# First activations and first weights through one DMA queue, normalised input from the first unit on, and equal blocks in the second token group

### What does this kernel compute?

```python
h = rmsnorm(x, g_mix)                       # x * rsqrt(mean(x*x) + EPS) * g_mix
z = jnp.einsum('btd,dc->btc', h, w_in)      # 1024 -> 2560
b_gate, c_gate, v, glu_val, glu_gate = jnp.split(z, 5, axis=-1)
u_b = glu_val * jax.nn.sigmoid(glu_gate)    # first computed here
conv_a, new_a = causal_dwconv(c_gate * v, hist_a, conv_a_w)
conv_b, new_b = causal_dwconv(u_b, hist_b, conv_b_w)      # width 31
y_b = silu(layernorm(conv_b + bias)); y_a = b_gate * conv_a
x = x + concat(y_a, y_b) @ w_out
h2 = rmsnorm(x, g_ffn)
x = x + (silu(h2 @ w_gate) * (h2 @ w_up)) @ w_down
y = rmsnorm(x, g_final)
```

### What was edited?

The first group's x goes through the same GpSimd queue as the weights, in halves of a block (1024, 1536 and 1536 elements per partition), interleaved with slabs 0 to 3. Slab 0 comes in two halves, slab 1 whole. SyncE's queue brings only the parameters at first, and waits with mask, conv weights and history until all of the first group's x is in. The two units on x times gain, and all that belonged to them, go. The first group's units run in another order, the statistics of block 0 come ahead of all units, and `apply_h` of blocks 1 and 2 stands behind units 2 and 5. `root` asks for its ScalarE table ahead of its waits. The second group's blocks are 384, 384 and 384 columns.

```diff
-BMAX = 448
+BMAX = 384
-    (224, 288, 0, [(0, 448), (448, 896), (896, 1152)]),
+    (224, 288, 0, [(0, 384), (384, 768), (768, 1152)]),
-RAW = [(0, 0), (1, 0)]
...
-        return RAW + [(0, 1), (1, 1), (2, 0), (2, 1), (3, 0), (3, 1)] + [(j, 2) for j in range(4)]
+        return [(0, 0), (1, 0), (2, 0), (0, 1), (1, 1), (2, 1), (3, 0), (3, 1)] + [(j, 2) for j in range(4)]
 # TensorE, unit()
-                    if n == 1:
+                    if n == 0:
                         w.wait_ge(*after("slab_half"))
-                    w.wait_ge(*after("slab_in", n))
+                    else:
+                        w.wait_ge(*after("slab_in", n))
...
+                    if n == 0 and kc == 4:
+                        w.wait_ge(*after("slab_in", 0))
 # TensorE, order
+            stat(0, "n1", 0)
-                    if g == 0 and i in (0, 1, 6):
-                        stat(0, "n1", min(i, 2))
+                    if g == 0 and i in (1, 5):
+                        stat(0, "n1", 1 if i == 1 else 2)
 # ScalarE
             def root(g, which, bi, dst):
+                table("natural_log_exp_and_others")
                 w.wait_ge(*after("stat", g, which, 7, bi))
...
-                table("natural_log_exp_and_others")
...
-                    if g == 0 and i == 2:
+                    if g == 0 and i == 1:
                         for dc in range(4, 8):
                             square(0, "n1", dc, 1)
+                    if g == 0 and i == 2:
                         root(0, "n1", 1, bcr)
                         table("sigmoid_and_others")
-                    if g == 0 and i == 6:
+                    if g == 0 and i == 4:
                         for dc in range(8):
                             square(0, "n1", dc, 2)
-                    if g == 0 and i == 7:
+                    if g == 0 and i == 5:
                         root(0, "n1", 2, bcr)
 # VectorE
-                apply_gain(0, dc)
+                apply_h(0, "n1", 0, dc)
...
-                    if raw(g, j, bi):
-                        scale_gate(g, j, bi)
                     glu(g, j, bi)
-                    if g == 0 and i == 1:
-                        for b in range(2):
-                            for dc in range(8):
-                                apply_h(0, "n1", b, dc)
-                    if g == 0 and i == 6:
+                    if g == 0 and i == 2:
+                        for dc in range(8):
+                            apply_h(0, "n1", 1, dc)
+                    if g == 0 and i == 5:
                         for dc in range(8):
                             apply_h(0, "n1", 2, dc)
 # GpSimd's queue
+            def load_first_x(bi, h):
+                n0, n1 = GROUPS[0][3][bi]
+                at, n = BLOCK_AT[0, bi], n1 - n0
+                name = "x_in0_%d" % (2 * bi + h)
+                e.dma_start(out=row(xin, 0, bi, 4 * h, 4), in_=x_d[:, at + 4 * h * n:at + 4 * (h + 1) * n]).then_inc(
+                    sem[name], hit(name, ("x_in", 0, 2 * bi + h), by=16))
...
-            for k in range(4):
-                ends = [("slab_in", 0)] if k == 3 else []
-                e.dma_start(out=wsl[:, 0, 512 * k:512 * k + 512], in_=w8_d[0][:, 512 * k:512 * k + 512]).then_inc(
-                    sem["slab_in0"], hit("slab_in0", *ends, by=16))
-            for k, name, ev in ((0, "slab_half", ("slab_half",)), (1, "slab_in1", ("slab_in", 1))):
-                e.dma_start(out=wsl[:, 1, 1024 * k:1024 * k + 1024], in_=w8_d[1][:, 1024 * k:1024 * k + 1024]).then_inc(
+            for k, name, ev in ((0, "slab_half", ("slab_half",)), (1, "slab_in0", ("slab_in", 0))):
+                load_first_x(0, k)
+                e.dma_start(out=wsl[:, 0, 1024 * k:1024 * k + 1024], in_=w8_d[0][:, 1024 * k:1024 * k + 1024]).then_inc(
                     sem[name], hit(name, ev, by=16))
-            w.wait_ge(*after("x_in", 0, 4))
-            for n in range(2, NSLOT):
-                load_slab(n)
+            load_slab(1)
+            for h in range(2):
+                load_first_x(1, h)
+            load_slab(2)
+            for h in range(2):
+                load_first_x(2, h)
+            load_slab(3)
 # SyncE's queue
-            load_x(0)
+            w.wait_ge(*after("x_in", 0, 5))
```

More of the change, by code:

```diff
@@ L105 @@
     _at += P * (_N + _S)
-RAW = [(0, 0), (1, 0)]
-def raw(g, j, bi):
-    return g == 0 and (j, bi) in RAW
 def glu_units(g):
     if g == 0:
-        return RAW + [(0, 1), (1, 1), (2, 0), (2, 1), (3, 0), (3, 1)] + [(j, 2) for j in range(4)]
+        return [(0, 0), (1, 0), (2, 0), (0, 1), (1, 1), (2, 1), (3, 0), (3, 1)] + [(j, 2) for j in range(4)]
     return [(j, 0) for j in range(4)] + [(j, bi) for j in range(4) for bi in range(1, NB)]
@@ L182 @@
     + ["sum_done"]
-    + ["xg_done", "gs_done", "sr_done", "slab_half"]
+    + ["slab_half"]
     + ["par_in", "wc_in", "mask_in", "hist_a_in", "hist_b_out", "nap_out", "nas_out"]
@@ L286, in x_load @@
         def x_load(g, bi, dc):
-            if g == 0:
-                return dc // 2 if bi == 0 else 2 + 2 * bi + dc // 4
             return 2 * bi + dc // 4
@@ L408, in glu @@
                 hs = lambda bi, kc: row(hT, g, bi, kc)
-                if raw(g, j, bi):
-                    h1 = lambda bi, kc: ("xg", bi, kc)
-                    hs = lambda bi, kc: row(cbuf, g, bi, kc)
                 unit(slab_glu(g, j), 0, 8, hs, g, "val", (g, j), bi, "val_free", h1)
-                unit(slab_glu(g, j), 1, 8, hs, g, "gate", (g, j), bi, "gs" if raw(g, j, bi) else "sig", h1, free=(bi == NB - 1))
+                unit(slab_glu(g, j), 1, 8, hs, g, "gate", (g, j), bi, "sig", h1, free=(bi == NB - 1))
+            stat(0, "n1", 0)
             for g in range(NG):
@@ L605, in act_program @@
                         table("sigmoid_and_others")
[L606 to L614, removed]
+                    w.wait_ge(*after("gate", g, j, bi))
+                    t = tmp_buffer("sig", g, j, bi)
+                    e.activation(tmp[:, t, 0:n1 - n0], ps[:, bank_of["gate", g, j, bi], 0:n1 - n0], AF.Sigmoid).then_inc(
                         sem["sig_done"], hit("sig_done", ("sig", g, j, bi)))
@@ L708, in build_conv_weights @@
                 e.tensor_tensor(*conv_weight_operands(j, q), ALU.mult).then_inc(sem["wq_done"], hit("wq_done", ("cw", g, j, q)))
[L710 to L725, removed]
             def glu(g, j, bi):
@@ L729, in glu @@
                 w.wait_ge(*after("sig", g, j, bi))
[L730 to L734, removed]
                 w.wait_ge(*after("val", g, j, bi))
@@ L1125, in load_x @@
             def load_x(g):
-                i = 0
                 for bi, (n0, n1) in enumerate(GROUPS[g][3]):
                     at, n = BLOCK_AT[g, bi], n1 - n0
[L1130 to L1141, removed]
+                    for b in under(g, bi):
+                        w.wait_ge(*after("fu", g - 1, 1, 10, b))
+                    for h in range(2):
+                        i = 2 * bi + h
                         name = "x_in%d_%d" % (g, i)
-                        e.dma_start(out=row(xin, g, bi, d0, step), in_=x_d[:, at + d0 * n:at + (d0 + step) * n]).then_inc(
+                        e.dma_start(out=row(xin, g, bi, 4 * h, 4), in_=x_d[:, at + 4 * h * n:at + 4 * (h + 1) * n]).then_inc(
                             sem[name], hit(name, ("x_in", g, i), by=16))
-                        i += 1
             def load_residual(g):
```

### What did one profiled run look like?

The page is one execution under the profiler, slowest core; times in us unless marked ns, Lnnn a source line. Parts: engine busy times, 40 slices in busy tenths (PEclk is TensorE's granted clock), DMA queues, the critical chain, the costliest instruction groups (busy, mean ns, idle before and its releaser), DMA issues.

```text
span 868.8 us, 14180 instructions; the slowest of 8 cores (861.9 to 868.8 us)
## 1 busy us (share of the span) xinstructions
PE 831.4 (96%) x4920; PEld 798.3 (92%) x4920; DVE 376.7 (43%) x701; ACT 245.5 (28%) x493; POOL 141.6 (16%) x196
## 2 busy tenths in 40 slices
PE   3799999999999999999999899999999999999995
PEld 3589999999999999999999899999999999999994
DVE  1436868761222321222767668873222222222227
ACT  3342335531110011125552226542111001111232
POOL 2002100620000100004500100360000000000243
PEclk9689999999999999999999999999999999999998
DMA  7519736654434544359529874442442454342505
GB/s 219 189 41 321 173 112 195 198 189 146 146 100 134 179 147 146 131 146 306 163 74 338 253 195 157 182 149 97 144 131 68 134 161 132 128 143 71 201 0 219
DMA packets 34437, 138.03 MB, mean 159 GB/s; under 512 B 4016, under 2 KB 14704, under 8 KB 25392
## 3 DMA queue, kind: packets, MB, share of 16 engines
q0 software_dynamic: 17920, 100.21, 36.0%
q1 hardware_dynamic: 16160, 36.38, 13.6%
q10 hardware_dynamic: 288, 0.52, 0.2%
HBM read 118.88 MB, written 10.03 MB: 148 GB/s over the span
## 4 chain that ended last, share of the span: by engine, by line
PE 91%; DMA 4%; DVE 2%; issue 1%; ACT 1%; SPq 0%; POOL 0%; DVEq 0%; ACTq 0%; POOLq 0%
PE ps L355 77%; PE ps L374 6%; PE ps L390 5%; DMA cbuf<-yfT 2%; DMA wsl<-w 2%; PE ps L338 2%; DVE X L695 1%; PE ps L403 0%; PE ps L399 0%; ACT L479 0%; SPq L1179 0%; ACT sq L501 0%; POOL wsl L1070 0%; ACT bcr L522 0%; ACT bcr L525 0%
## 5 line engine op out<-in xcount | busy, mean ns | idle before, releaser
L355 PE MATMUL ps<-hT,wsl 128*128 128x256 f32 (+2 forms) x2944 | 501.4, 331 | 5.1 <-DVE hT L688 4.2
L355 PEld LDWEIGHTS ps<-hT,wsl 128*128 128x128 f32 x2944 | 479.2, 191 | 24.7 <-issue 9.4
L355 PE MATMUL ps<-yfT,wsl 128*128 128x384 f32 (+2 forms) x1176 | 194.6, 325 | 1.1 <-DMA wsl<-w 1.1
L355 PEld LDWEIGHTS ps<-yfT,wsl 128*128 128x128 f32 x1176 | 187.6, 189 | 6.3 <-issue 1.6
L857 DVE TENSOR_TENSOR yfT<-ps,tmp 128x256 fp32r<-128x256 f32 (+2 forms) x132 | 70.6, 536 | 262.2 <-PE ps L355 259.8
L653 ACT ACTIVATE tmp<-ps 128x256 f32<-128x256 f32 (+2 forms) x132 | 62.2, 474 | 361.0 <-PE ps L355 360.9
L1021 POOL DMA_DIRECT2D wsl<-w x68 | 37.9, 558 | 488.2 <-PE ps L355 472.9
L863 DVE TENSOR_TENSOR X<-X,ps 128x256 f32<-128x256 f32 (+2 forms) x96 | 50.5, 531 | 109.3 <-PE ps L355 81.1
L501 ACT ACTIVATE sq<-X 128x256 fp32r<-128x256 f32 (+2 forms) x96 | 46.9, 505 | 73.0 <-DVE X L863 52.2
L1058 POOL TENSOR_TENSOR cvp<-cvp,sq 128x256 f32<-128x256 f32 (+2 forms) x48 | 49.4, 1037 | 28.5 <-ACT sq L501 26.0
L1021 POOL DMA_DIRECT2D wsl<-wd x28 | 14.9, 531 | 171.6 <-PE ps L355 171.6
(11 more groups left out here) (65 smaller groups left out, 439.9 us busy)
## 6 DMA issues: line engine op xcount, KB each, us to landing
wsl<-w POOLq DMA_DIRECT2D x68, 1024.0 KB, 6.2
wsl<-wd POOLq DMA_DIRECT2D x28, 704.0 KB, 4.8
xin<-xT SPq DMA_DIRECT2D x4, 896.0 KB, 12.4
X<-xT SPq DMA_DIRECT2D x4, 896.0 KB, 6.5
yT<-X SPq DMA_DIRECT2D x8, 448.0 KB, 2.7
xin<-xT SPq DMA_DIRECT2D x4, 768.0 KB, 6.2
X<-xT SPq DMA_DIRECT2D x4, 768.0 KB, 10.4
yT<-X SPq DMA_DIRECT2D x4, 768.0 KB, 18.2
```

What stands on the lines that cost most here:

```text
L355: mm = e.matmul(ps[:, k, 0:n1 - n0], weights[:, (kc * mw + m) * 128:(kc * mw + m + 1) * 128], src(bi, kc), start=(kc == 0), stop=(kc == kc ...
```

### How fast was the old version?

| | |
|---|---|
| time, median of 3 runs | 869.25 us (868.02 to 887.67) |
| profiled execution, its own time | 870.33 us |
| its span on the slowest core (core 6) | 868.8 us |
| spans of the 8 cores | 861.9 to 868.8 us |
| mean granted TensorE clock of the cores | 0.982 to 0.989 |
| TensorE busy, share of the span | 831.4 us, 96% |
| VectorE, ScalarE, GpSimd busy | 376.7, 245.5, 141.6 us |
| HBM read and written | 118.88 MB, 10.03 MB |

### What did the forecast say?

TensorE was taken to bound the kernel. Unit nine ending near 47.5 us, plus 2.5 us clock losses, gave 50 against 60.26: a 10 us gain, equal blocks nothing, tail +0.5 us; 859 us predicted, range 853 to 864.

### Faster or slower?

Run time went down by 1.2%.

The changed kernel takes 858.39 us (median of 4 runs, 857.91 to 874.34) against 869.45 us for the kernel before on the same chip: ratio 0.9876, 95% interval 0.9854 to 0.9899. The profiled execution took 858.79 us; its spans are 851.9 to 857.1 us, with a mean granted clock of 0.986 to 0.992. In some executions (the 874.34 here) the cores of one die had a lower granted clock and took longer, and they are left out of the times in the table of the experiments, but on the chip of four of the experiments cores 0 to 3 ran so in every execution (0.94 to 0.96, cores 4 to 7 mostly 0.97), so that these four are also compared on cores 4 to 7 alone.

The account below looks back on a forecast made before the run.

Parts of the forecast that it names:

- TensorE bounds the kernel, so the change pays only where it shortens TensorE's ramp.: Whole kernel: only a shorter first stage, up to the ninth glu unit's end at 60.26 us, can gain; 10 us expected.
- Second group: 540 against 549 ns per weight tile: Second group's matmuls: three of 384 columns take 540 ns, 448, 448 and 256 take 549; nothing within error.
- One queue with 4 KB runs should move about 330 GB/s from 3.5 us on: First loads: rate between the 200 and 420 GB/s seen; 2.1 MB must land before the first unit ends.
- TensorE starts near 12.5; units 0 to 2 end near 23.: First stage: statistics, root and first product take some 3.5 us after loading; VectorE paces the first sum.
- Block 1's product stands behind the third unit's gating, itself behind a table load: First restart: unit 3 starts near 25.5 us, its first sum paced by VectorE at 0.54 us per product.
- mostly hidden: Second restart, in the first stage: the wait for block 2 (the third block) costs little; no size given.
- Clock losses of 2.5 us, the ninth unit done at 50.: First stage: unit nine ends near 47.5 us without clock losses; 2.5 us more charged, giving 50.
- The end of the kernel: +0.5 us, as its last block is 128 columns longer.: Tail: last block grows by 128 columns, but VectorE carries no backlog of 448-column products into it; +0.5 us.

Follow-up runs that it names:

- the new start alone: The changed kernel with the second group's blocks put back to 448, 448, 256 columns: 881.31 us against 886.61 of the kernel before, ratio 0.994.

### Why the total was right and two of its terms were wrong

The forecast was 859 us and the kernel took 858.4 (869.4 before). The forecast made all of the gain, 10 us, in the first stage, and called the equal blocks of the second group worth nothing. Measured, core by core and averaged, the first stage gave 5.7 us and the second group 4.8. Two misses of four to five microseconds cancelled, and that the total came within 1 us was luck.

**The main cause, first half: the loads of the first stage stand in one queue in order of need, with no wait between them.** The kernel before fetched slabs 2 and 3 of the weights only once the first half of x's second block had landed, and the trace had holes (down to 13 GB/s) between loads. By 12.5 us both kernels had received 2.4 MB (median of the cores), by 25 us 4.9 before and 6.5 after. With the new order of work but the old loading, the third unit (the sums of one channel tile over one block) waited for its weights until 28.8 us (median of the cores), the first stage ended at 68.7 us, and the time was 882.5 us, 0.3 less than the 882.8 us of the kernel before with equal blocks alone (886.6 before, on the same chip; by cores 4 to 7 alone, whose clock was higher, 867.7, 868.5 and 872.1). With the new loading the third unit starts at 24.6 us and the stage ends at 64.4 us instead of 69.7. The gain is that a third unit (2.06 us) fits into the gap before the second block is ready, and that the gap ends 3.0 us sooner: 29.4 us instead of 32.4. The length of the pieces is a small part at most: with 2 KB pieces for the first 2 MB the stage ended 0.8 us later, and the ratio was 0.9885 instead of 0.9876, the intervals overlapping. Whether two queues would do as well, if nothing waited between their loads, was not tried.

**The main cause, second half: 384-384-384 is cheaper than 448-448-256 for the same 1,152 columns.** Equal blocks alone took 3.8 us off (886.61 to 882.82; 3.6 on cores 4 to 7), and the new start alone 5.3 (4.0). Matmuls of one size begin 203, 173 and 120 ns apart at 448, 384 and 256 columns, and a half FFN of 528 matmuls fell from 92.40 to 91.52 us on every core.

**A third part, not isolated.** In the kernel before four of the eight cores began the second group's conv 0.5 to 3.3 us late, waiting for a DMA, and the slowest core was the one that waited longest. No core of the changed kernel did. Some 2 us of the 11 may lie there: of the cores that had not waited the slowest ended at 866.3 us, and core 6 at 868.8.

Step by step:

- *"TensorE bounds the kernel, so the change pays only where it shortens TensorE's ramp."* The first part held. The second did not: a busy TensorE can also be given cheaper matmuls.
- *Second group: 540 against 549 ns per weight tile, "nothing within error".* This step failed. The difference, 9 ns, was seen and set aside without its count: 752 weight tiles meet three blocks each in the second group, and 752 x 9 ns is 6.8 us. Busy times of overlapping matmuls overstate it; by the time of the half FFN (176 tiles, 0.88 us) it is 5.0 ns, 3.8 us for the 752. The Trainium skill, TensorE: Matmul & The Clock Gate, "Back-to-back issue gap", gives N/2.4 + 2.5 ns for the isolated gap between matmuls of N columns, which is linear, so that both splits would cost the same (an estimate from that page: 487.5 ns each). The trace differs: over N/2.4 it has 13 ns at 256 and 384 columns and 16 ns at 448, and the measurement decides.
- *"One queue with 4 KB runs should move about 330 GB/s from 3.5 us on": x's first block at 8.5 us, slab 0 at 10, the second block at 16.5, the third at 23.* This step failed, in two ways. Up to 12.5 us the rate was lower: the 2.1 MB of x's first block and slab 0 (the first 1 MB of weights) were complete at 11.4 us (median), on the slowest core at 12.5, and that core moved 111 GB/s between 8.75 and 10 us where six of the others had 282 to 403. The kernel before had received as much by then, so its 2 KB pieces were not what had held it back. From 12.5 to 25 us the rate was as forecast, 322 to 353 GB/s by core, but there the forecast's own sum is off: at 330 GB/s the 4.72 MB up to the end of the second block take until 17.8 us, not 16.5, and the 7.34 MB up to the third until 25.7, not 23. Measured, these amounts were there at 19.9 and 27.8 us. Why the first microseconds are slow was not tried.
- *"TensorE starts near 12.5; units 0 to 2 end near 23."* 14.5 and 26.7 us. But this 2 us at the start was not what cost: with x's first block put ahead of the weights the first unit began at 13.0 us, the fourth at 29.1 instead of 29.4, and the last down projection at the same 796.1 us. The restart hangs on the second block, whose last squares began at 21.6 and 21.8 us in the two kernels.
- *"Block 1's product stands behind the third unit's gating, itself behind a table load."* Right: with the products placed ahead of the gating the fourth unit began at 27.3 us instead of 29.4, and the stage ended 4.2 us sooner. The third block, at the second restart, was forecast as "mostly hidden". TensorE's idle time there was short (0.79 us on the slowest core), but the pace was not hidden: the ninth unit, the first on it, took 6.6 us (median), the first eight matmuls 0.53 us apart behind VectorE's products, and 3.4 us with the products placed ahead. There TensorE idled 2.8 us instead, for a PSUM bank that the late gating had not freed, so the ninth unit started only 0.6 us sooner.
- *Clock losses of 2.5 us, the ninth unit done at 50.* It was done at 55.8. The fourth unit started 3.9 us late, and from there on 24.5 us were forecast and 26.4 measured. The 2.5 us came from a stretch of 80 matmuls of the kernel before, which took 16.7 us where the forecast had 13 due. By the distances between starts 12.1 were due, and of the 4.6 lost 2.5 were VectorE's pace in the first eight (0.53 us apart instead of 0.173), which the forecast had charged already, and some 2 us the clock. On the slowest core TensorE restarted at 30.02 us after 3.26 us of idling and at 50.20 after 0.79, each time with eight matmuls at VectorE's pace, and the granted clock fell to a mean of 0.66 from 30 to 40 us and again from 50 to 60, that is, a part of these stretches ran at the lower level of 1.2 GHz; from 40 to 50 us it was 1.00. 48 matmuls that take 8.3 us at 173 ns took 13.3: VectorE's pace in their first eight cost 2.5 us, and the next ones, which began 0.32 us apart up to 38.3 us, cost 2.3. Core 6, whose granted clock stayed at 1.00 from 50 to 60 us, took 24.8 us from the fourth to the tenth unit, and the slowest core 26.9.
- *The end of the kernel: +0.5 us, as its last block is 128 columns longer.* Not seen: from the last down projection to the end 58.4 us in both.

The windows of the slowest core of the changed kernel (window, length, then busy us and count of TensorE, weight loads, VectorE, ScalarE, GpSimd; granted clock, DMA share, GB/s):

```profile
20.00:30.00 10.00, 6.76 (x48) 6.55 (x47) 1.92 (x5) 7.38 (x14) 0.00 (x0) 1.00 1.00 332
30.00:40.00 10.00, 9.62 (x30) 7.90 (x31) 4.14 (x8) 2.96 (x8) 0.00 (x0) 0.66 0.21 67
40.00:50.00 10.00, 9.41 (x60) 9.03 (x58) 1.59 (x4) 6.21 (x11) 0.00 (x0) 1.00 0.01 2
50.00:60.00 10.00, 9.33 (x29) 7.73 (x30) 5.11 (x11) 0.54 (x2) 0.53 (x1) 0.66 0.00 1
```

What stays open: whether equal blocks or the earlier start took away the late entry into the conv. In the traces of each alone it is all but gone (no core with equal blocks alone, one core with 0.6 us with the new start alone), but the kernel before was not traced on that chip. Open too is how the parts add: 7.6 to 9.1 us there, 11.1 for the whole change on its own chip.

### What carries over to other kernels?

Multiply a difference of a few nanoseconds by its count before calling it noise: 5 ns on 752 weight tiles were worth nearly as much as the rebuilt start. A unit put in to fill a gap is worth only what the arrival of its weights allows: put the loads of a ramp in order of first use, and let none of them wait for another to land. And ask of each chain at a restart (here squares, column sum, root, product) which work stands in the engine's order ahead of it without need; moving the products of two blocks in front of one gating each was worth 4 us of the stage, though at the second block the gating then freed TensorE's PSUM bank late. Read more than one core before a rate is called the chip's: the slowest core's first 10 us were not like those of the other seven.

### What did the runs show of the hardware?

- With all eight cores loading from the start, a core received 1.8 MB in its first 10 us (median; 1.2 to 2.0 with one queue, 1.5 to 1.9 with two) and then 322 to 353 GB/s from 12.5 to 25 us with pieces of 6 and 8 KB in one queue. The latter agrees with the Trainium skill, DMA: Bandwidth & Descriptors, "Where 436 GB/s comes from", which has about 358 GB/s as the HBM limit of a core; single slices of 1.25 us reached 442.
- Matmuls in long runs at full clock begin 13 ns further apart than N/2.4 at 256 and 384 columns, and 16 ns at 448 (120, 173 and 203 ns).
- A gap of 3.26 us at TensorE, with eight matmuls at VectorE's pace behind it, was followed by a window of 10 us at a mean granted clock of 0.66; the matmuls of 384 columns that ran at the lower level began 0.32 us apart instead of 0.173, and the 48 matmuls lost 2.3 us by it.
